# Layer 0's mixer: gate and value columns before the query, key and value columns, and the long convolution's taps between later columns' steps

### Which function is being tuned?

```python
def _mixer_conv_delta(h, buf_a, buf_qkv, s0, w_in, conv_a_w, conv_a_b, ln_a_g, ln_a_b, conv_qkv_w,
                      a_log, dt_bias, gdn_norm_g, w_out):
    B, T, _ = h.shape
    z = h @ w_in
    ...
    glu = z[..., :D_A] * jax.nn.sigmoid(z[..., D_A:o1])
    ca, new_buf_a = _causal_dwconv(glu, buf_a, conv_a_w)
    ya = jax.nn.silu(_layernorm(ca + conv_a_b, ln_a_g, ln_a_b))
    qkv, new_buf_qkv = _causal_dwconv(z[..., o1:o2], buf_qkv, conv_qkv_w)
    qkv = jax.nn.silu(qkv)
    ...
    od, s_new = _gated_delta(q, k, v, g, beta, s0)
    od = _rmsnorm(od, gdn_norm_g) * jax.nn.silu(gate.astype(jnp.float32))
    mixed = jnp.concatenate([ya.astype(h.dtype), od.reshape(B, T, GDN_HEADS * GDN_DV).astype(h.dtype)], axis=-1)
    return mixed @ w_out, new_buf_a, new_buf_qkv, s_new
```

### What does the change do?

The weight columns are laid out anew: the four gate and four value blocks come first, then q, k and v, then the output gates. TensorE does 20 of the 24 blocks, and two more of them, before the delta part's first matmuls on the normed keys. VectorE does part of the long convolution's taps between the gates' steps, and one tap behind each pair of operations of the short convolutions; what is left goes four at a time between the delta part's steps. The samples' share of the long convolution goes to GpSimd as one product over all taps and a tree of sums. Weight chunks are still issued by ScalarE, each behind a wait on the columns of the chunk that it overwrites. The layer norm gets an earlier key. SyncE issues 18 copies instead of 20 ahead of its wait. The tiles' decay arrays are also laid out at the tiles' own widths.

```diff
@@ -221,6 +221,7 @@
+AB_COLUMNS = [4, 0, 5, 1, 6, 2, 7, 3] + [8 + n for n in QC] + [20, 21, 22, 23]
 
-    job_key = lambda j, half: 5.5 + 1.15 * (2 * j + half)
-    JOBS_A = [(kind, c) for c in range(4) for kind in ("gate", "value")] + [("out", c) for c in range(4)]
-    MEAN_KEY = MAIN + 10.5
+    JOBS_A = [(kind, c) for c in range(4) for kind in ("gate", "value")]
+    JOBS_A += [("qkv", i) for i in range(12)] + [("out", c) for c in range(4)]
+    FIRST_QKV, FIRST_OUT = 8, 20
+    OUT_KEYS = {22: 7.5, 23: 10.5}
+    TAILS_KEY = 13.5
+    MEAN_KEY = 20.5
...
+        windows = P.sb("windows", [128, DEC_B, DEC_T, CAW])
...
-                roll(4)
+                roll(2)
                 sp.dma_start(S0[:].rearrange("p b h n -> p (b h n)"), T["state_rows"]).then_inc(state_in, 16)
                 sp.dma_start(T["out_conv_a_s"][0, :, 0:26, :], T["state_conv_a"][0, :, 4:30, :]).then_inc(stored, 16)
...
 
-                def column(i):
-                    s = i // 4
-                    if i % 4 == 0:
+                def column(j):
+                    s = j // 4
+                    if j % 4 == 0:
                         pe.wait_ge(w_in[s % 2], 16 * (s // 2 + 1))
-                    if i >= 2:
-                        pe.wait_ge(z_ready, i - 1)
+                    if j >= 2:
+                        kind, c = JOBS_A[j - 2]
+                        pe.wait_ge({"gate": sig_done, "value": glu_done, "qkv": z_ready, "out": gate_done}[kind], c + 1)
                     for k in range(KC):
-                        last = mm(acc_of(i), wring[:, s % 2, k, i % 4 * 128:i % 4 * 128 + 128], hT[:, k, :],
+                        last = mm(acc_of(j), wring[:, s % 2, k, j % 4 * 128:j % 4 * 128 + 128], hT[:, k, :],
                                   start=(k == 0), stop=(k == KC - 1))
                     last.then_inc(col_ready, 1)
...
-                    for j, (kind, c) in enumerate(JOBS_A):
-                        s = {"gate": 3, "value": 4, "out": 5}[kind]
...
-                    yield job_key(12, 0)
+                    for j, key in OUT_KEYS.items():
+                        yield key
+                        column(j)
+                    yield TAILS_KEY
                     pe.wait_ge(last_a_ready, 2)
                     pe.wait_ge(gate_done, 3)
...
-                column(2)
-                column(3)
+                for j in range(2, 6):
+                    column(j)
                 pe.wait_ge(delta_in, 16 * 5)
                 lanes.run(at[0, "wide pe"])
-                column(4)
+                column(6)
+                column(7)
                 lanes.run(at[0, "cross pe"])
-                for i in range(5, 8):
-                    column(i)
-                    if i > 5:
-                        sums(2 * i - 12)
-                        sums(2 * i - 11)
-                for i in range(8, 12):
-                    column(i)
-                    sums(i - 4)
+                for j in range(8, 11):
+                    column(j)
+                for j in range(11, 20):
+                    column(j)
+                    if j < 19:
+                        sums(j - 11)
+                column(20)
                 q_tails(0)
                 q_tails(1)
                 for i in range(8):
                     widen(i)
                 q_tails(2)
+                column(21)
                 lanes.run()
...
                 def load(s):
+                    act.wait_ge(col_ready, 4 * (s - 1))
                     nc.scalar.dma_start(wring[:, s % 2], T["w_ab"][:, s]).then_inc(w_in[s % 2], 16)
 
-                take(0)
-                take(1)
+                def load_out(half):
+                    act.wait_ge(col_ready, 20 + 4 * half)
+                    nc.scalar.dma_start(wring[:, half], T["w_out0"][:, half]).then_inc(w_out_in[half], 16)
+
+                sigmoid(0)
...
+                sigmoid(1)
                 ch.step(A(alog[:], alog[:], ACT.Exp))
                 ch(A(gt[:], gt[:], ACT.Exp, scale=-1.0))
                 A(gt[:], gt[:], ACT.Ln, bias=1.0).then_inc(turn["gates"], 1)
-                take(2)
-                take(3)
                 load(2)
-                take(4)
+                sigmoid(2)
+                sigmoid(3)
                 for t in range(3):
                     exps(t)
-                for i in range(4):
+                take(0)
+                load(3)
+                take(1)
+                for i in range(2, 12):
+                    take(i)
+                    if i in (4, 8):
+                        load(3 + i // 4)
+                    silu(i - 2)
+                for i in range(10, 12):
                     silu(i)
-                    if i < 3:
-                        take(5 + i)
-                    if i == 2:
-                        load(3)
-                for i in range(4, 8):
-                    take(4 + i)
-                    if i == 7:
-                        load(4)
-                    silu(i)
+                gate_out(0)
+                load_out(0)
                 act.wait_ge(eps_done, 1)
                 A(rs[:], rs[:], ACT.Sqrt).then_inc(root_done, 1)
                 copy_tail(0)
                 copy_tail(1)
-                for i in range(8, 12):
-                    silu(i)
+                act.wait_ge(glu_done, 4)
+                A(last_a[:, :, 0:30], pa[:, :, SEQ:SEQ + 30], ACT.Copy).then_inc(last_a_ready, 1)
+                A(last_a[:, :, 30:62].rearrange("p c (b t) -> p c b t", b=DEC_B),
+                  sa[:, :, :, 30:34], ACT.Copy).then_inc(last_a_ready, 1)
                 copy_tail(2)
...
+                for c in range(1, 4):
+                    gate_out(c)
+                load_out(1)
...
+                pool.wait_ge(a_in, 32)
+                for c in range(4):
+                    own = sa[:, c, :, :]
+                    shifted = bass.AP(tensor=own.tensor, offset=own.offset,
+                                      ap=[list(own.ap[0]), list(own.ap[1]), [1, DEC_T], [1, CAW]])
+                    taps_of = over(over(wa[:, c, 0:CAW], 1, DEC_T), 1, DEC_B)
+                    dst = ca[:, c, SEQ:]
+                    pool.wait_ge(glu_done, c + 1)
+                    ch(G.tensor_tensor(windows[:], shifted, taps_of, ALU.mult))
+                    terms = windows[:].rearrange("p b t k -> p (b t) k")
+                    ch(G.tensor_tensor(terms[:, :, 0:15], terms[:, :, 0:15], terms[:, :, 16:31], ALU.add))
+                    for n in (8, 4, 2):
+                        ch(G.tensor_tensor(terms[:, :, 0:n], terms[:, :, 0:n], terms[:, :, n:2 * n], ALU.add))
+                    ch(G.tensor_tensor(dst, terms[:, :, 0], terms[:, :, 1], ALU.add))
+                    G.tensor_scalar(dst, dst, wa[:, c, 31:32], None, ALU.add).then_inc(samples_done, 1)
...
+                begin_at = (0, 19, 31, 36)
+                taps = sorted(((c, k) for c in range(4) for k in range(CAW)), key=lambda e: (begin_at[e[0]] + e[1], e[0]))
+                tapped = {}
+
+                def tap(n=1):
+                    for _ in range(n):
+                        if not taps:
+                            return
+                        c, k = taps.pop(0)
+                        if k == 0:
+                            if c == 0:
+                                dve.wait_ge(a_in, 32)
+                                dve.wait_ge(padded, 3)
+                            ch.step(TS(ca[:, c, 0:SEQ], pa[:, c, 0:SEQ], wa[:, c, 0:1], wa[:, c, 31:32], ALU.mult,
+                                       ALU.add))
+                        else:
+                            dve.wait_ge(dve_steps, tapped[c])
+                            ch.step(STT(out=ca[:, c, 0:SEQ], in0=pa[:, c, k:k + SEQ], scalar=wa[:, c, k:k + 1],
+                                        in1=ca[:, c, 0:SEQ], op0=ALU.mult, op1=ALU.add))
+                        tapped[c] = ch.n
+
...
                 def convolve(i):
                     ci = QC[i]
@@ -743,20 +782,25 @@
                         dve.wait_ge(q_in, 32)
                     dst = conv[:, ci, SEQ:].rearrange("p (b t) -> p b t", b=DEC_B)
                     for k in range(CQW):
-                        if k:
-                            ch.settle(lag=1)
-                        tap = wq[:, ci, k:k + 1]
+                        w = wq[:, ci, k:k + 1]
                         if k == 0:
-                            ch.step(TS(conv[:, ci, 0:SEQ], pq[:, ci, 0:SEQ], tap, None, ALU.mult))
-                            ch.step(TS(dst, sq[:, ci, :, 0:DEC_T], tap, None, ALU.mult))
+                            ch.step(TS(conv[:, ci, 0:SEQ], pq[:, ci, 0:SEQ], w, None, ALU.mult))
+                            prompt = ch.n
+                            ch.step(TS(dst, sq[:, ci, :, 0:DEC_T], w, None, ALU.mult))
+                            sample = ch.n
                         else:
-                            ch.step(STT(out=conv[:, ci, 0:SEQ], in0=pq[:, ci, k:k + SEQ], scalar=tap,
+                            dve.wait_ge(dve_steps, prompt)
```

(96 more changed lines are left out.)

33 lines of the change are left out of this document (3 added, 30 removed).

### What did one profiled run look like?

How to read it: one execution, slowest core, us unless ns; L and a number is a source line. 1 busy time by engine, 2 the same in 40 slices (tenths; PEclk the granted TensorE clock), 3 DMA queues, 4 the chain that set the end, 5 groups by cost and what they waited for, 6 DMA issues and landing times. The chain is left out here.

```text
span 2356.2 us, 25516 instructions
## 1 busy us (share of the span) xinstructions
PE 1977.2 (84%) x8902; PEld 966.3 (41%) x8902; DVE 1298.6 (55%) x3308; ACT 757.8 (32%) x2225; POOL 653.9 (28%) x650
## 2 busy tenths in 40 slices
PE   7799779887788888866999999989887788888765
PEld 5578645442233332222435654555443233332221
DVE  4485948666667766654100311038666667766754
ACT  3200014343334434433111221124343344434443
POOL 0000004443344354331010000104443444444441
PEclk9897789998999999977999999999999999999977
DMA  9999959999999999997997787828999999999995
GB/s 316 370 333 352 363 194 362 427 426 428 427 427 427 423 405 427 427 427 283 384 392 266 275 308 303 311 112 337 427 427 427 426 427 427 426 427 427 427 427 228
DMA packets 123903, 874.97 MB, mean 371 GB/s; under 512 B 19742, under 2 KB 29726, under 8 KB 38775
## 3 DMA queue, kind: packets, MB, share of 16 engines
q0 software_dynamic: 92160, 662.74, 67.5%
q1 hardware_dynamic: 30751, 198.03, 23.0%
q10 hardware_dynamic: 864, 12.58, 1.4%
HBM read 861.99 MB, written 118.81 MB: 416 GB/s over the span
## 5 line engine op out<-in xcount | busy, mean ns | idle before, releaser
L1570 PE MATMUL tail_acc<-tail_ring,tail_diag 128*128 128x512 f32 x1248 | 617.5, 623 | 131.8 <-ACT tail_diag L1417 130.7
L1717 POOL DMA_INDIRECT tail_ring<-in_peer_uv,tail_idx x348 | 364.9, 1049 | 862.3 <-PE tail_acc L1570 452.6
L1296 DVE CUSTOM_DVE_ANT_0 tail_ring<-tail_ring,all_h 128x1024 f32<-128x1024 f32 x348 | 424.2, 1223 | 261.2 <-DMA tail_ring<-in_peer_uv,tail_idx 259.1
L1570 PE MATMUL tail_acc<-mid_wring,tail_diag 128*128 128x512 f32 x800 | 391.7, 621 | 70.9 <-ACT tail_diag L1417 70.7
L1570 PEld LDWEIGHTS tail_acc<-tail_ring,tail_diag 128*128 128x128 f32 x1248 | 221.4, 193 | 504.0 <-ACT tail_diag L1417 323.2
L1296 DVE CUSTOM_DVE_ANT_0 mid_wring<-mid_wring,all_h 128x1024 f32<-128x1024 f32 x228 | 278.6, 1224 | 172.3 <-DMA mid_wring<-in_peer_uv,tail_idx 172.0
L1409 ACT ACTIVATE tail_gelus<-tail_dots 128x1 f32<-128x1 f32 x576 | 116.4, 202 | 722.5 <-DVE tail_dots L1296 722.1
L1717 POOL DMA_INDIRECT mid_wring<-in_peer_uv,tail_idx x228 | 251.0, 1101 | 319.6 <-PE tail_acc L1570 267.1
L1838 PE MATMUL mix_acc<-mid_wring,all_hT 128*128 128x512 f32 x576 | 273.8, 611 | 1.5 <-PEq L80 1.4
L1570 PEld LDWEIGHTS tail_acc<-mid_wring,tail_diag 128*128 128x128 f32 x800 | 143.8, 194 | 301.8 <-ACT tail_diag L1417 181.5
L1417 ACT ACTIVATE tail_diag<-all_ident,tail_weights 128x128 f32<-128x128 f32 x512 | 205.5, 401 | 24.3 <-PE tail_acc L1570 7.8
(11 more groups left out here) (399 smaller groups left out, 2017.0 us busy)
## 6 DMA issues: line engine op xcount, KB each, us to landing
mid_wring<-in_w_qkv SPq DMA_DIRECT2D x18, 2048.0 KB, 8.9
mix_ring<-in_kT POOLq DMA_DIRECT2D x16, 1024.0 KB, 9.6
mix_ring<-in_v_rows POOLq DMA_DIRECT2D x16, 1024.0 KB, 9.7
out_kv_s<-in_cache_kv_w SPq DMA_DIRECT2D x8, 2016.0 KB, 69.1
mix_ring<-in_kT POOLq DMA_DIRECT2D x16, 768.0 KB, 11.2
mix_ring<-in_v_rows POOLq DMA_DIRECT2D x16, 768.0 KB, 8.6
mid_wring<-in_w_ab ACTq DMA_DIRECT2D x4, 2048.0 KB, 27.2
tail_w_big<-in_w_query SPq DMA_DIRECT2D x8, 1024.0 KB, 11.3
```

Source lines behind the costliest of these rows:

```text
L1296: V.tensor_tensor_reduce(out=u, in0=u, in1=h[:, g, :], scale=1.0, scalar=0.0, op0=ALU.mult, op1=ALU.add, accum_out=dots[:, n:n + 1]).then_ ...
L1570: last = mm(acc[g][:, c * 512:(c + 1) * 512], diag[:, n % DIAGS, :], v[:, c * 512:(c + 1) * 512], start=first, stop=final)
L1717: pool.indirect_dma_start(slot(r), None, table, bass.IndirectOffsetOnAxis(ap=idx[:, j, i:i + 1], axis=0)).then_inc(landed[r], 16)
```

### How fast was the old version?

| | before |
|---|---|
| time, median of 3 (lowest, highest) | 2352.38 us (2351.0, 2361.53) |
| profiled execution: its time, its span | 2358.02 us, 2356.2 us |
| mean granted TensorE clock | 0.937 |
| TensorE, VectorE, ScalarE, GpSimd busy | 1977.2, 1298.6, 757.8, 653.9 us |
| HBM read and written | 861.99 MB, 118.81 MB |

### What did the forecast say?

The prediction took the mixer to be bound by the TensorE-VectorE chain and the DMA cache copies; with the chain near 295 us, copies and stores would end the phase about 12 us earlier: 2352.4 - 12 = 2340 us, between 2324 and 2353.

### What happened to the run time?

New time over old: 1.0131, so slower.

The changed kernel takes 2386.97 us (median of four, 2386.5 to 2387.06) against 2355.85 us for the kernel before in the same comparison: a ratio of 1.0131, 95% interval 1.0104 to 1.0158. It is slower by 31 us. The profiled spans differ by 2384.7 - 2356.2 = 28.5 us.

The account below looks back on a forecast made before the run.

Parts of the forecast that it names:

- Where the chain ends: In the mixer, the TensorE and VectorE compute chain was to end 20 to 35 us earlier, near 295 us instead of 323.
- The back stretch: Later part of the mixer's chain: roughly 110 prompt taps (43 us) and ten of twelve later columns were to leave it.
- the front: Early part of the mixer: to grow by an estimated 20 us, chunks coming one behind another in full DMA traffic.
- The copies: Cache copies on the DMA engines: no shorter, ending near 302 us; stores behind them end the phase at 310 to 313.
- The way to the other side: Five chunks under full DMA traffic delay "cross" 40 us, copy queue dry 15 us: 2359 us; chance of slower 0.11.
- The samples on GpSimd: The samples' operations of the long convolution go from VectorE to GpSimd, which was to save VectorE 20 us.

### Why was the prediction wrong?

The forecast was a gain of 12 us, to 2340 us (2324 to 2353), by a compute chain that ends 20 to 35 us earlier and copies that hold the phase's end at 310 to 313 us. The kernel became 31 us slower, ratio 1.0131 (1.0104 to 1.0158).

**The main cause** is that the weight chunks land late beside the cache copies, which makes the short convolution's tail late. The compute chain behind the tail and the copy queue, which waits for the tail, are then both late. The change puts 21 of the projection's 24 column blocks ahead of the short convolution's tail, and thereby ahead of the delta part, so that weight chunks 2 to 5 are needed one directly after another while cache rows are copied from memory to memory. Beside these copies a chunk of 2 MB takes 27 us to land, where alone it takes 7.4 us, and TensorE uses one up in four blocks of 4.66 us, 18.6 us. Each of the chunks 3, 4 and 5 was also issued only once TensorE had begun on the one before it. TensorE waited 18.0 and 12.9 us for chunks. With the copies held back (only 2 of 43 issued early) both waits vanished, the short convolution's tail was out at 140.7 us instead of 177.2, and the compute chain ended at 310.0 us instead of 346.3; that kernel, measured once, took 2435.58 us, since the copies then came last. With only the issues of chunks 4 and 5 moved one step earlier the kernel took 2369.14 us instead of 2386.97.

**Where the chain ends.** Predicted 20 to 35 us earlier, measured 23.3 us later (346.3 us against 323.0). Two terms were in it. The back stretch, from the short convolution's tail going out to the chain's last operation, shrank from 214.4 to 169.1 us. With nine column blocks and 111 of the 124 prompt taps gone from it, that part of the argument was right: a chain 20 to 35 us shorter with a front 20 us longer needs a gain of 40 to 55 us here, and 45.3 us was measured. The step that failed is the front: it was said to grow by an estimated 20 us and grew by 68.6 (from 108.6 to 177.2 us). Of these, 36.5 us are the chunks beside the copies, by the run with the copies held back. The other 32.1 us are the work that was moved there; as an estimate, nine more blocks of 4.15 us are 37 us, part of which fits into TensorE's idle time of before (it was busy for 12.23 of 20 us at 80 us). So even the part without waits was sized 12 us too low.

**How it could have been seen.** The profile's page of the kernel before has the landing time of these chunks in its list of DMA issues (the last number is the median, in us):

```profile
mid_wring<-in_w_ab ACTq DMA_DIRECT2D x4, 2048.0 KB, 27.2
```

Before the change the chunks were taken apart by the delta part's work, the third of these four issued at 91.71 us and the fourth at 189.19; TensorE waited for one only once, for 3.5 us. Laid end to end, the new order asks for four chunks of 27 us with little but 18.6 us of work to hide each, and the issue order allows one under way at a time. That "the chunks now come one behind another in full DMA traffic" stood in the forecast, but no sum was made of it.

**The copies.** Predicted to end near 302 us, or a few us later should their queue run dry. It did run dry, from about 136 us to 177.9 us, since only 18 copies were ahead of a wait that got 69 us longer. As an estimate from the DMA share, which falls to 0.4 to 0.5 between 341 and 344 us, the copies ended near 342 us, and the stores behind them near 351. So the forecast was right that the copies and stores hold the phase's end, but at 353.6 us and not at 310 to 313: this is a second term that was sized 40 us too low, and it has the same root, the late tail. Beyond the chain's own lateness it cost 6.0 us: the next phase began 7.3 us behind the chain instead of 1.3. The dry queue by itself isn't the main cause. When 30 copies were issued ahead of that wait instead of 18, the gap was gone and the kernel took 2394.84 us: chunk 5, which had landed in the gap in 7.4 us, now cost a third wait of 13.49 us, and the chain ended at 357.5 us instead of 346.3.

**The way to the other side.** The forecast named just this one as its strongest rival: five chunks in a row under full DMA traffic make the front 40 us longer and leave the copy queue dry for 15 us, with 2359 us in the end. The mechanism was right and both sizes too small: 69 us and some 42 us.

**The samples on GpSimd.** The samples' part of the long convolution, moved to GpSimd, was to save VectorE 20 us. It took some of VectorE's time all the same where it ran beside it: 46 prompt taps held VectorE for 28.26 us between 20 and 72 us, and for 20.38 us once GpSimd's work was moved away. Yet that run took 2385.33 us, ratio 1.0113 against 1.0131 with intervals that overlap, since the front then waited for chunk 2 instead. The mechanism is real, and no cost of it in time is shown here.

**What stays open.** The two edits that help the chunks and the copies together gave 2373.22 us, still above the kernel before (ratio 1.0058, 1.0042 to 1.0075). Whether the new order could win with the chunks given precedence over the copies, without delaying these, wasn't tried. Nor was the issue of chunk 3 ever moved by itself, though the longest wait, 18.0 us, is for this chunk. The last column out of the chunk that it overwrites was done at 66.0 us; the issue came at 76.80 us, since ScalarE's program has the gates' exponentials and the copy of chunk 2's first column ahead of it. How much of the 18.0 us these 10.8 us are stays open.

### What carries over to other kernels?

When work is reordered, lay the transfers end to end beside the compute that hides them, with the landing time that the page shows in that very traffic, not with that of an idle queue: 27 us against 18.6 us of work is a wait, whatever the engines' shares say. Look also at what stands in an issuing engine's program ahead of each load: a load behind a step that needs the load before it keeps one transfer under way. And when a transfer queue waits on a compute step, moving this step later moves the queue, so that the same change can starve the engines first and hold the end later.

### What did the runs show of the hardware?

A weight chunk queued behind another on the same queue gained little. In the kernel with the issues of chunks 4 and 5 moved one step earlier, chunk 4 was issued at 84.97 us, 8.7 us behind the one before, it was first used 22.9 us after that one, where a chunk by itself beside the copies took 27 us and one without copies 7.4 us.

In the changed kernel an operation of VectorE on two tensors in SBUF, and one on a single SBUF tensor with per-partition scalars, ended only with the GpSimd operation beside them: 2.43 us beside 2.15 us and 2.33 us beside 2.13 us, where they take 0.48 and 0.41 us alone. An operation that read PSUM and per-partition scalars, started at 69.19 us beside a GpSimd product of 2.16 us, took 0.35 us and wasn't held. The Trainium skill, page "SBUF — State Buffer", section "🔬 SBUF: two separate sides", says that the two engines share a port pair by an exclusive lock and that the loser blocks for the whole instruction; the trace agrees in the two that were held.

TensorE's first block after each of the two waits began at half clock. The windows of the changed kernel around the first wait's end (PEclk is the column before the DMA share):

```profile
100.00:104.00 4.00, 0.31 (x1) 0.31 (x2) 0.00 (x0) 0.00 (x0) 0.00 (x0) 0.50 1.02 364
104.00:108.00 4.00, 4.00 (x9) 2.85 (x9) 0.00 (x0) 0.00 (x0) 0.00 (x0) 0.50 1.01 309
108.00:112.00 4.00, 4.00 (x15) 2.46 (x15) 1.14 (x4) 1.47 (x4) 0.00 (x0) 0.94 1.04 344
```

The granted clock was 0.50, that is 1.2 GHz, after an idle stretch of 18 us, and the block took 6.48 us instead of 4.15; the one after the 12.87 us wait took 6.59 us. So the two waits cost 4.8 us beyond their length. The Trainium skill, page "TensorE: Matmul & The Clock Gate", section "What's actually happening", describes the slower state as the one of an idle engine that activity lifts; the trace agrees.

The clock also moves the chain's end. The delta part ends with steps in sequence, one chunk of tokens each. These are VectorE's state updates of two of them, first in the changed kernel, then in the one with GpSimd's work on the samples moved behind the short convolution's tail:

```profile
315.77 1.12 DVE L937 SCALAR_TENSOR_TENSOR mix_S<-mix_S,mix_exp_gcum,mix_banks 128x128 f32<-128x128 f32 x4 [3.21 <-PE mix_banks L562]
323.17 1.12 DVE L937 SCALAR_TENSOR_TENSOR mix_S<-mix_S,mix_exp_gcum,mix_banks 128x128 f32<-128x128 f32 x4 [3.23 <-PE mix_banks L562]
```

```profile
316.69 1.12 DVE L937 SCALAR_TENSOR_TENSOR mix_S<-mix_S,mix_exp_gcum,mix_banks 128x128 f32<-128x128 f32 x4 [1.43 <-PE mix_banks L562]
321.12 1.12 DVE L937 SCALAR_TENSOR_TENSOR mix_S<-mix_S,mix_exp_gcum,mix_banks 128x128 f32<-128x128 f32 x4 [1.44 <-PE mix_banks L562]
```

One step takes 7.40 us in the first and 4.43 us in the second. The granted clock was 0.50 from 317 to 337 us in the first, and 1.00 and then 0.96 from 309 to 329 us in the second. Over the last three steps together this is 21.9 against 13.3 us, more than the 7.6 us by which the stretch from the tail's store to the chain's end was shorter in the second (161.5 us against 169.1). So a few us of difference between two chain ends can be the clock's and not the edit's.
